# Residual updates that also sum the squares for the next RMSNorm, and a sixth weight slot

## What was changed

Squares and sums of the norm (`stat_add`) are put behind each residual update, chunk by chunk; the norm that follows (`pre=True`) begins at the root. This is done at all four residual updates of a tile and in the halo pass; only the first norm of a tile, behind the load of x, and the one of the memory tokens sum their squares as before. The sums have bank 6 for themselves, so that the ring of banks has 5 instead of 6 members, and the LayerNorm of the conv branch uses bank 5 in place of bank 6. The weight ring has 6 slots instead of 5; room for it comes from `brow`, cut from 1536 to 1024 columns.

```diff
-NSLOT = 5
+NSLOT = 6
...
-        i = ps_ctr[0] % 6
+        i = ps_ctr[0] % 5
...
-    def rmsnorm(src, src_b, gcol, n, dst, dst_b, nchunks=DC, dst_f32=False):
-        pt, pb = ps_next()
-        for c in range(nchunks):
-            i = ring("sq", 2)
-            S.add("act", lambda e, i=i, c=c: e.activation(sq[:, i, 0:n], src[:, c, 0:n], AF.Square),
-                  reads=[src_b[c]], writes=[sq_b[i]])
-            mm(pt[:, 0:n], ones_bf[:, :], sq[:, i, 0:n], c == 0, c == nchunks - 1,
-               [sq_b[i], ones_b], [pb])
+    def stat_add(src, src_b, c, n):
+        i = ring("sq", 2)
+        S.add("act", lambda e, i=i, c=c: e.activation(sq[:, i, 0:n], src[:, c, 0:n], AF.Square),
+              reads=[src_b[c]], writes=[sq_b[i]])
+        mm(psum[6][:, 0:n], ones_bf[:, :], sq[:, i, 0:n], c == 0, c == DC - 1,
+           [sq_b[i], ones_b], [psum_b[6]])
+
+    def rmsnorm(src, src_b, gcol, n, dst, dst_b, nchunks=DC, pre=False):
+        pt, pb = psum[6], psum_b[6]
+        if not pre:
+            for c in range(nchunks):
+                stat_add(src, src_b, c, n)
...
-    def ffn(tag, gcol, n):
-        rmsnorm(hT, hT_b, gcol, n, xn, xn_b)
+    def ffn(tag, gcol, n, pre=False):
+        rmsnorm(hT, hT_b, gcol, n, xn, xn_b, pre=pre)
...
                 out=hT[:, c, 0:n], in0=po[:, 0:n], scalar=0.5, in1=hT[:, c, 0:n],
                 op0=ALU.mult, op1=ALU.add),
                 reads=[pob, hT_b[c]], writes=[hT_b[c]])
+            stat_add(hT, hT_b, c, n)
...
-    brow = sb("brow", [P, 2, 1536], BF16)
+    brow = sb("brow", [P, 2, 1024], BF16)
...
-        ps_s, ps_sb = psum[6], psum_b[6]
+        ps_s, ps_sb = psum[5], psum_b[5]
         ps_q, ps_qb = psum[7], psum_b[7]
...
                 S.add("dve", lambda e, c=c, po=po: e.tensor_tensor(
                     out=hT[:, c, :], in0=po[:, :], in1=hT[:, c, :], op=ALU.add),
                     reads=[pob, hT_b[c]], writes=[hT_b[c]])
+                stat_add(hT, hT_b, c, TT)
...
-        rmsnorm(hT, hT_b, V_G_XAT, n, xn, xn_b)
+        rmsnorm(hT, hT_b, V_G_XAT, n, xn, xn_b, pre=True)
...
-        ffn("2", V_G_FFN2, TT)
-        rmsnorm(hT, hT_b, V_G_FIN, TT, acc, acc_b)
+        ffn("2", V_G_FFN2, TT, pre=True)
+        rmsnorm(hT, hT_b, V_G_FIN, TT, acc, acc_b, pre=True)
```

More of the change, by code:

```diff
@@ L547, in setup_consts @@
         S.add("pool", lambda e: e.memset(brow[:, :, :], 0.0), writes=[brow_b])
-        S.add("dve", lambda e: e.tensor_copy(brow[0:1, 0, :], rowsf[0:1, :]), reads=[rowsf_b, brow_b], writes=[brow_b])
-        S.add("dve", lambda e: e.tensor_tensor(out=brow[0:1, 1, :], in0=rowsf[0:1, :], in1=brow[0:1, 0, :],
+        S.add("dve", lambda e: e.tensor_copy(brow[0:1, 0, :], rowsf[0:1, 0:1024]), reads=[rowsf_b, brow_b], writes=[brow_b])
+        S.add("dve", lambda e: e.tensor_tensor(out=brow[0:1, 1, :], in0=rowsf[0:1, 0:1024], in1=brow[0:1, 0, :],
                                                op=ALU.subtract), reads=[rowsf_b, brow_b], writes=[brow_b])
@@ L631, in mixer @@
         n = TT
-        rmsnorm(hT, hT_b, V_G_MIX, n, xn, xn_b)
+        rmsnorm(hT, hT_b, V_G_MIX, n, xn, xn_b, pre=True)
         mixer_a_proj(n, HALO)
@@ L865, in build_program @@
         ffn("1", V_G_FFN1, HALO)
-        rmsnorm(hT, hT_b, V_G_MIX, HALO, xn, xn_b)
+        rmsnorm(hT, hT_b, V_G_MIX, HALO, xn, xn_b, pre=True)
         mixer_a_proj(HALO, 0)
```

## The computation

```python
def rms_norm(x, g):
    return x * rsqrt(mean(x * x, axis=-1, keepdims=True) + 1e-6) * g

h = x
h = h + 0.5 * swiglu(rms_norm(h, ffn1_norm), ffn1_w_gu, ffn1_w_down)   # D 1024, F 2816
n = rms_norm(h, mix_norm)
...                     # n @ w_in: conv branch (width 31), gating branch, two gates
h = h + merged @ w_out
h = h + memory_cross_attention(rms_norm(h, xattn_norm), memn, w_q, w_kv, w_o)  # 4 heads, 256 tokens
h = h + 0.5 * swiglu(rms_norm(h, ffn2_norm), ffn2_w_gu, ffn2_w_down)
return rms_norm(h, final_norm)
```

## Where the time went without the edit

| | |
|---|---|
| time, 2 runs | 5445.19 and 5745.82 us, median 5595.5 |
| profiled execution | 5438.73 us, span 5437.0 us on the slowest core |
| spans of the 8 cores | 5408.3 to 5437.0 us |
| mean granted TensorE clock | 0.871 to 0.874 |
| TensorE matmul busy | 4174.2 us (77%) |
| VectorE busy | 1688.1 us (31%) |
| ScalarE busy | 1506.9 us (28%) |
| GpSimd busy | 174.1 us (3%) |
| DMA | 588.21 MB, mean 108 GB/s |

### Its profile

The page is one execution under the profiler, slowest core; times in us unless marked ns, Lnnn a source line. Parts: engine busy times, 40 slices in busy tenths (PEclk is TensorE's granted clock), DMA queues, the critical chain, the costliest instruction groups (busy, mean ns, idle before and its releaser), DMA issues.

```text
span 5437.0 us, 57013 instructions; the slowest of 8 cores (5408.3 to 5437.0 us)
## 1 busy us (share of the span) xinstructions
PE 4174.2 (77%) x18536; PEld 1825.4 (34%) x18536; DVE 1688.1 (31%) x3052; ACT 1506.9 (28%) x2738; POOL 174.1 (3%) x219
## 2 busy tenths in 40 slices
PE   2119867688787978979777987879778987879778
PEld 1104322243333433433333433334334333334234
DVE  1002333123433243232442233332442233332442
ACT  0001531014421162123421163112521153212621
POOL 1100011000000000000000000000000000000000
PEclk7559988889888998989888998989888998989889
DMA  9999239933223312333123312333024312233023
GB/s 151 150 176 185 78 75 162 166 118 103 70 88 125 128 47 93 129 115 121 47 93 128 128 63 93 105 127 133 32 93 143 128 63 80 99 136 128 32 93 105
DMA packets 202202, 588.21 MB, mean 108 GB/s; under 512 B 55841, under 2 KB 128417, under 8 KB 154434
## 3 DMA queue, kind: packets, MB, share of 16 engines
q1 hardware_dynamic: 83810, 522.69, 28.8%
q0 software_dynamic: 118112, 61.87, 11.2%
HBM read 629.61 MB, written 78.64 MB: 130 GB/s over the span
## 4 chain that ended last, share of the span: by engine, by line
PE 67%; DVE 10%; DMA 9%; ACT 5%; issue 5%; another core or an unknown queue 2%; POOL 1%; DVEq 0%; SPq 0%; ACTq 0%; POOLq 0%
PE ps L394 66%; DMA wscratch<-ffn_w_gu 4%; DVE sb_rstd L437 2%; DMA sb_xs<-x 2%; DMA wscratch<-ffn_w_down 2%; DVE sb_rstd L846 2%; ACT sb_sq L428 1%; DVE sb_tmpf L739 1%; DVE sb_acc L723 1%; DVE sb_acc L440 1%; ACT sb_sq L698 1%; ACT L434 1%; DVE sb_acc L720 1%; POOL wscratch L287 1%
## 5 line engine op out<-in xcount | busy, mean ns | idle before, releaser
L394 PE MATMUL ps<-sb_xn,sb_wslots 128*128 128x512 bf16 (+2 forms) x9248 | 2085.7, 383 | 393.8 <-DVE sb_xn L440 206.1
L394 PEld LDWEIGHTS ps<-sb_xn,sb_wslots 128*128 128x128 bf16 x9248 | 891.0, 100 | 1561.4 <-issue 604.3
L394 PE MATMUL ps<-sb_hid,sb_wslots 128*128 128x512 bf16 (+1 forms) x5040 | 1131.1, 380 | 192.0 <-DMA sb_wslots<-wscratch 105.6
L394 PEld LDWEIGHTS ps<-sb_hid,sb_wslots 128*128 128x128 bf16 x5040 | 485.6, 99 | 814.3 <-issue 270.6
L469 DVE TENSOR_TENSOR sb_hid<-ps,sb_tmpf 128x512 bf16<-128x512 f32 (+1 forms) x374 | 247.5, 662 | 1112.4 <-PE ps L394 1102.1
L428 ACT ACTIVATE sb_sq<-sb_hT 128x512 bf16<-128x512 f32 (+2 forms) x344 | 194.1, 600 | 1240.4 <-PE ps L394 681.8
L467 ACT ACTIVATE sb_tmpf<-ps 128x512 f32<-128x512 f32 (+1 forms) x374 | 214.3, 574 | 1080.1 <-PE ps L394 1078.8
L394 PE MATMUL ps<-sb_aT,sb_dg 128*128 128x512 bf16 x1984 | 441.1, 379 | 9.7 <-ACT sb_dg L685 9.7
L685 ACT ACTIVATE sb_dg<-sb_identb,sb_vecs 128x128 bf16<-128x128 bf16 x1024 | 397.0, 402 | 28.2 <-PE ps L394 1.8
L689 DVE TENSOR_SCALAR sb_dg<-sb_identb,sb_vecs 128x128 bf16<-128x128 bf16 x960 | 241.9, 254 | 384.5 <-PE ps L394 361.5
L394 PE MATMUL ps<-sb_sq,sb_ones_bf 128*128 128x512 bf16 (+2 forms) x472 | 182.3, 404 | 186.2 <-ACT sb_sq L698 96.6
(11 more groups left out here) (91 smaller groups left out, 1846.3 us busy)
## 6 DMA issues: line engine op xcount, KB each, us to landing
sb_wslots<-wscratch SPq DMA_DIRECT2D x371, 1024.0 KB, 4.9
sb_wslots<-wscratch SPq DMA_DIRECT2D x136, 704.0 KB, 4.2
wscratch<-ffn_w_gu POOLq DMA_DIRECT2D x44, 512.0 KB, 10.0
sb_xs<-x SPq DMA_DIRECT2D x32, 512.0 KB, 4.5
y<-sb_osb SPq DMA_DIRECT2D x32, 512.0 KB, 2.7
wscratch<-w_in POOLq DMA_DIRECT2D x12, 1024.0 KB, 133.1
wscratch<-ffn_w_down POOLq DMA_DIRECT2D x16, 704.0 KB, 45.9
wscratch<-w_kv POOLq DMA_DIRECT2D x4, 1024.0 KB, 42.1
```

What stands on the lines that cost most here:

```text
L394: S.add("pe", lambda e: e.matmul(out, lhsT, rhs, start=start, stop=stop), reads=reads, writes=writes)
```

## Forecast, written ahead of the run

TensorE was taken to bound the kernel; 368 us of stops, less 40 hidden and 25 for the slot, left about 300, which with 50 for the clock on 5438.7 gave about 5790 us, range 5670 to 5960.

## Measured

The kernel now needs 6.9% more time.

The changed kernel is slower: the ratio of its time to the time before is 1.069, 95% interval 1.066 to 1.073. The profiled execution took 5822.4 us (before 5438.7), with spans of 5802.5 to 5820.6 us over the cores; the five shortest timed runs lie between 5820.8 and 5827.1 us. The median of all its 11 timed runs is 5971.6 us, because in some executions of every version the cores of one die or of both get a lower clock; the ratio and all that follows count the other, undisturbed runs alone.

A forecast was written before the change was run, and what follows sets the result against it.

The forecast's parts named there:

- One stop: In the residual projections, each chunk's sum waits for add and square: 2.0 us start to start, 1.8 us lost.
- One place: Each residual projection with its norm: eight stops and sums cost 16.2 us, 4.7 us is removed, net growth 11.5 us.
- What stays: Behind the last chunk, root, reciprocal and first scaled chunk keep their 6.68 us wait; only 4.7 us of squares go.
- The first tile and the sixth slot: First tile's weight waits hide perhaps 40 us of stops; the sixth slot takes 25 of 55.0 us after 900 us.
- The clock: In the two projections of 8 matmuls per chunk, granted clock may drop: 50 us counted, 221 us at 0.50 throughout.
- The smaller ring of banks: Five banks instead of six cost little, as five hold a head's five results.

## Review

### Why the prediction was right

The forecast was 5790 us, slower by 6.5%; measured were 5822 us and a ratio of 1.069. **The main cause is that each sum matmul sits in TensorE's in-order queue directly behind the chunk that it depends on.** With the sums moved behind the next chunk's matmuls, and nothing else altered, the kernel took 5387 us, a ratio of 0.993 to the kernel before in place of 1.069. TensorE's waits for squares went from 58.2 to 460.4 us with the change.

- **One stop.** It was put together from the chain of before as 0.38 + 0.06 + 0.69 + 0.1 + 0.63 + 0.14, 2.0 us from the start of a chunk's last matmul to the start of its sum. It is 2.09 us: the handovers are 0.10, 0.15 and 0.14 us, and the timeline of before already has 0.11 us for the first (2183.77 to 2183.88). Over eight stops that is 0.7 us more for a place.
- **One place.** Forecast plus 11.5 us, whatever the number of matmuls in a chunk; eight stops of 2.0 us are 16.0 us, so that the 16.2 in this sum is 0.2 too high. The down projections grew by 12.2 and 12.3 us. Changing only the two down projections of a tile, half of the places, gave a ratio of 1.033, about half of the loss.
- **What stays.** The 6.68 us from the last sum to the first scaled chunk did not move: 206.1 us over the kernel before, 206.2 us after. Summing early could take away only the 4.7 us behind the last chunk, and it brings more than it takes only if it costs nothing inside the stream.
- **The first tile and the sixth slot.** This is the part of the sum that failed. 40 us of the stops were taken as hidden in the first tile's waits for weights, and 25 us of the 55.0 us of weight waits after 900 us were credited to the slot. But all 55.0 us lie in the first tile, which ends at 1104.8 us; the seven later tiles had no wait for weights that a slot could take. So both terms drew on the same waits: they make the first tile 19 us shorter (11.5 for each of four places, less 40, less 25), and it took 711.2 us before and 710.7 us after. The stops were not free in it. With six slots and five banks but without early sums it took 687.7 us (mean of the cores), with early sums in the down projections alone 701.0 us, and with all of them, in the other series of runs, 707.8 us: of some 50 us about 20 were paid and 30 hidden. They offset what the slot takes off. How much the slot takes off stays open between two figures: slot and banks alone took 5419.9 us against 5424.4 us in the middle before, 4.5 us, while the first tiles of the two traces differ by 19 us, across two series.
- **The clock.** 50 us were counted for the two projections of 8 matmuls per chunk. `w_out` and `w_o` grew by 14.5 and 13.5 us, 2.3 and 1.3 us more than a down projection; over seven tiles, that is about 25 us of clock. So the sign and the place were right and the size was too large. The forecast priced a low clock throughout, but it does not last through the stops: it was 0.61 in 13 us around the first chunks of `w_o` and 1.00 in the 19.4 us behind them. In `w_out` the fall is the work of the early sums: a wait of 2.08 us, one matmul, a stop of 1.66 us, and then 0.56, where without the stop the projection ran at 1.00. In `w_o` the clock also starts low without them (0.88 over 13.98 us before the change) and comes back, and the stops stretch that low part out: in the version with late sums the 10 matmuls at the start passed in 3.57 us, at 0.53, and from there on the clock was 1.00. The Trainium skill, "TensorE: Matmul & The Clock Gate", section "Wait — 56ns, not 53.3ns?", gives 426.7 ns between starts of such matmuls when the array is cold and 215.7 ns when warm; the trace agrees, with 0.43 us between weight loads in a slow chunk of `w_o` and 0.216 us between matmuls at 1.00.
- **The smaller ring of banks.** Taken as nearly free, and it is: the attention stage, from its first matmul to the last wait for its result, took 22.8 us with six banks and 22.8 us with five.

The sum by what was measured: four places make 52.5 us in a tile, so 368 us over seven tiles, clock included, where the forecast had 322 and 50; nothing in the first tile, where it had -19; 5 us before it; and the rest up to 384 us, 11 us, in the seven tiles outside the four places. In the places a clock taken too dear and stops taken too cheap nearly cancel, 4 us in all. So the forecast owes its main part to a mechanism that the runs show, and the closeness of the total in part to errors that offset each other.

### What to carry to other kernels

An instruction that depends on a result of the same engine, by way of two other engines, must not be queued directly behind that result; it belongs one unit of independent work later. Where that engine bounds the stage, the price of getting it wrong can be read before the change: the two helpers' durations and three handovers, times the number of units, whatever the unit's own length; here the low clock came on top in the short units. A credit for hidden time needs the place of the waits as well as their sum: two terms must not draw on the same waits. Moving a reduction into the loop that makes its inputs gains only what it takes off the tail, here 4.7 us of a tail of 11.4 us, of which the version with late sums kept about 1.4 us in a place ((619.8 - 614.0) / 4); compare that with what the loop then pays.

### What the runs showed of the hardware

Two things had not been expected. First, matmuls that are busy about half of the time, with a stop of 1.7 us in every 3.8, ran at the full clock for the later chunks of a projection (1.00 over 19.4 us), yet at the head of `w_out` two waits close together (2.08 and 1.66 us, with one matmul between them) brought the clock from 1.00 down to 0.56, and it took two chunks with stops, 0.64 over 9.5 us, until it was back at 1.00. Second, the stops per chunk cost less in a tile that waits for its weights, but not nothing: those of the two down projections cost 13 us in the first tile (687.7 and 701.0 us) and 24.5 us in a later one.
